# Routed experts: turns of 128 and 64 slots in alternation, and the next tokens cast and split by two engines

## What was changed

The eight turns become four pairs: a turn of 128 slots, then one of 64. The experts keep the room that their rank gives them; only their order is new (ranks 0, 4, 1, 5, 2, 6, 3, 7). So a large turn now gathers 64 rows for the turn that follows and a small one 128, with a low part of full width. In the small turns the cast of the next tokens moves from VectorE to ScalarE, and the four banks are taken at tiles 31, 33, 35 and 37 of the turn, between weight tiles, where VectorE took all four at tile 31. The loops run over three pairs, with the last pair outside the loop. `NATIVE` is empty, so `whole` is never true.

```diff
+def token_pair(j):
+    i, odd = divmod(j - TOKENS_FROM, 2)
+    return i if odd == 0 and 0 <= i < KT // 2 else None
+NATIVE = ()
...
-                    with pe.Fori(0, LARGE) as e:
-                        turn(e, False)
+                    with pe.Fori(0, PAIRS - 1) as p:
+                        turn(large_turn(p))
+                        turn(small_turn(p))
                     pe.wait_ge(routing_ready, 1)
                     overflow = pe.value_load(extra_flag[0:1, 0:1], min_val=0, max_val=1)
-                    with pe.Fori(LARGE, N_EXP) as e:
-                        turn(e, True)
+                    turn(large_turn(PAIRS - 1))
+                    turn(small_turn(PAIRS - 1))
...
-                kind, m = "s_" if e >= LARGE else "", HALF if e + 1 >= LARGE else P
+                kind, m = ("s_", P) if e % 2 else ("", HALF)
...
+                    def token_high(i):
+                        done(("s_gather", i))
+                        bank = pair(banks["v"][(g.took["s_gather", i] - 1) % 4], 2, P)
+                        act.activation(xe_high[:, 2 * i:2 * i + 2, :], bank, ACT.Copy).then_inc(g.x_high, 1)
...
                             round_hidden(CHUNKS - 1)
+                        elif token_pair(j) is not None:
+                            token_high(token_pair(j))
...
+                step.then(dve.tensor_scalar(turn_back, rank, float(LARGE) - 0.5, -float(N_EXP - 1), ALU.is_gt, ALU.mult))
...
+                step.now(dve.scalar_tensor_tensor(turn_at, rank, 2.0, turn_back, ALU.mult, ALU.add))
+                step.then(dve.tensor_tensor(holds, eight(turn_at, 1), eight(iota8, 2), ALU.is_equal))
...
+                    def token_low(e, i):
+                        dve.wait_ge(g.x_high, 5 + e * (KT // 2) + i + 1)
+                        bank, s = pair(bank_in(("s_gather", i)), 2, P), slice(2 * i, 2 * i + 2)
+                        took_it(dve.tensor_tensor(xe_low[:, s, :], bank, xe_high[:, s, :].bitcast(F32), ALU.subtract))
...
-                        elif j == GATE_UP + 3:
-                            transposed_tokens(e, done, "s_gather", True)
+                        elif token_pair(j) is not None:
+                            token_low(e, token_pair(j))
...
-                with dve.Fori(0, LARGE - 1) as e:
-                    expert(e, True)
+                with dve.Fori(0, PAIRS - 1) as p:
+                    expert(large_turn(p), True)
+                    small_expert(small_turn(p), True)
```

More of the change, by code:

```diff
@@ L93, with __init__, whole, parts @@
 EXP_MARKS = 2 * CHUNKS + DOWN - 1
+TOKENS_FROM = GATE_UP + 3
+def token_pair(j):
+    i, odd = divmod(j - TOKENS_FROM, 2)
+    return i if odd == 0 and 0 <= i < KT // 2 else None
+PAIRS = N_EXP // 2
+NATIVE = ()
+PAIR_PARTS = 2 * EXP_TILES - len(NATIVE)
+class Turn:
+    def __init__(self, e, parts_before, pair, small):
+        self.e, self.parts_before, self.pair, self.small = e, parts_before, pair, small
+    def whole(self, j):
+        return self.small and j in NATIVE
+    def parts(self, j):
+        return self.parts_before + j + 1 - (sum(i <= j for i in NATIVE) if self.small else 0)
+    def following(self):
+        if self.pair is None:
+            return plain_turn(self.e + 1)
+        return large_turn(self.pair + 1) if self.small else small_turn(self.pair)
+def large_turn(p):
+    return Turn(p * 2, p * PAIR_PARTS, p, False)
+def small_turn(p):
+    return Turn(p * 2 + 1, p * PAIR_PARTS + EXP_TILES, p, True)
+def plain_turn(e):
+    return Turn(e, e * EXP_TILES, None, False)
 class Groups:
@@ L393, in two_blocks @@
         turn_place, turn_share = turn_place_all[:, :, 0:N_EXP], pairs_of(32)
-        rank_key, rank, excess, order_f = (std_row[:, 8 * i:8 * i + 8] for i in range(4))
+        rank_key, rank, excess, order_f, turn_back, turn_at = (std_row[:, 8 * i:8 * i + 8] for i in range(6))
         def by_rank(a):
@@ L561, in wait_used, with rows_added @@
                 eng.wait_ge(used, count + (e - 1) * per)
[L563 to L567, removed]
+        def rows_added(pair, small):
+            return pair * 48 + 16 * (CLEARS + (1 if small else 0))
         block = ctx.enter_context(nc.Block())
@@ L930, in gather, with turn @@
                         g.end(mm, (key, i))
-                def turn(e, small):
+                def turn(t):
+                    e, small = t.e, t.small
                     g.begin_turn(e)
@@ L956, in split, with unsplit @@
                     def split(j, rows_):
-                        pe.wait_ge(g.split, e * EXP_TILES + j + 1)
+                        pe.wait_ge(g.split, t.parts(j))
                         return (a.rearrange("p (k n) -> p k n", k=rows_) for a in (high_tile(j), low_tile(j)))
+                    def unsplit(j, rows_):
+                        pe.wait_ge(g.raw_loads[j % RING], g.loaded_before + 16 * (j // RING + 1) + e * (16 * EXP_TILES // RING))
+                        return raw_tile(j).rearrange("p (k n) -> p k n", k=rows_)
                     def mark(mm):
@@ L989, in turn @@
                             for half in range(2):
-                                high, low = split(4 * c + 2 * n_ + half, KT // 2)
+                                j = 4 * c + 2 * n_ + half
+                                if t.whole(j):
+                                    whole = unsplit(j, KT // 2)
+                                else:
+                                    high, low = split(j, KT // 2)
                                 for i in range(KT // 2):
                                     k = half * (KT // 2) + i
-                                    if small:
+                                    if t.whole(j):
+                                        mm = pe.matmul(bank, xe_high[:, k, :].bitcast(F32), whole[:, i, :], start=(k == 0), stop=(k == KT - 1))
+                                    elif small:
                                         mm = both(bank, xe_high[:, k, :], high[:, i, :], low[:, i, :], k == 0, k == KT - 1)
@@ L1011, in turn @@
                             halves.append(g.begin("a", (down_, 1)))
-                        high, low = split(GATE_UP + d, 2)
+                        if t.whole(GATE_UP + d):
+                            whole = unsplit(GATE_UP + d, 2)
+                        else:
+                            high, low = split(GATE_UP + d, 2)
                         for i in range(2):
@@ L1016, in turn @@
                                 n_ = slice(h * 512, (h + 1) * 512)
-                                if small:
+                                if t.whole(GATE_UP + d):
+                                    mm = pe.matmul(halves[h], he_pairs[:, f, :].bitcast(F32), whole[:, i, n_], start=(f == 0), stop=(f == ET - 1))
+                                elif small:
                                     mm = both(halves[h], he_pairs[:, f, :], high[:, i, n_], low[:, i, n_], f == 0, f == ET - 1)
@@ L1056, in experts @@
                 if n == 0:
-                    with pe.Fori(0, LARGE) as e:
-                        turn(e, False)
+                    with pe.Fori(0, PAIRS - 1) as p:
+                        turn(large_turn(p))
+                        turn(small_turn(p))
                     pe.wait_ge(routing_ready, 1)
                     overflow = pe.value_load(extra_flag[0:1, 0:1], min_val=0, max_val=1)
-                    with pe.Fori(LARGE, N_EXP) as e:
-                        turn(e, True)
+                    turn(large_turn(PAIRS - 1))
+                    turn(small_turn(PAIRS - 1))
                 else:
                     with pe.Fori(0, N_EXP) as e:
-                        turn(e, False)
+                        turn(plain_turn(e))
                 g.close_turns(N_EXP)
@@ L1490, in _ @@
             overflow = ranked_experts(G)
-            sp.wait_ge(y_done, rows_added(N_EXP - 1))
+            sp.wait_ge(y_done, rows_added(PAIRS - 1, True))
             sp.wait_ge(group_done, G.after["s_gather", KT // 2 - 1] + (N_EXP - 1) * G.in_turn)
@@ L1576, in _ @@
                     if half.start:
-                        pool.wait_ge(y_done, rows_added(e) + 16)
+                        pool.wait_ge(y_done, rows_added(e // 2, True) + 16)
                     pool.indirect_dma_start(out=y_tokens, out_offset=bass.IndirectOffsetOnAxis(ap=put_at[0:half.stop - (half.start or 0), :], axis=0), in_=ye[half, :],
@@ L1852, in took_it, with round_tile, small_expert @@
                     ins.then_inc(g.took_sems["a"], 1)
-                def round_tile(e, j):
-                    wait_used(act, g, e, j)
-                    act.wait_ge(g.raw_loads[j % RING], g.loaded_before + 16 * (j // RING + 1) + e * (16 * EXP_TILES // RING))
+                def round_tile(t, j):
+                    if t.whole(j):
+                        return
+                    wait_used(act, g, t.e, j)
+                    act.wait_ge(g.raw_loads[j % RING], g.loaded_before + 16 * (j // RING + 1) + t.e * (16 * EXP_TILES // RING))
```

(84 more changed lines are left out.)

## The computation

```python
def swiglu(x, w_gate, w_up, w_down):
    return (jax.nn.silu(x @ w_gate) * (x @ w_up)) @ w_down

def moe_swiglu(xn, w_router, w_gate, w_up, w_down):
    ...
    top_vals, top_idx = lax.top_k(logits, TOP_K)
    top_w = jax.nn.softmax(top_vals, axis=-1)
    combine = jnp.sum(jax.nn.one_hot(top_idx, N_EXPERTS, dtype=jnp.float32) * top_w[..., None], axis=1)
    ...
    for e in range(N_EXPERTS):
        y = y + combine[:, e:e + 1] * swiglu(xt, w_gate[e], w_up[e], w_down[e])
    return y.reshape(bsz, s, d)
```

## Where the time went without the edit

| | us |
|---|---|
| median of three runs | 2574.0 |
| the profiled execution / its span | 2571.94 / 2570.2 |
| TensorE busy | 2382.2 (93%) |
| VectorE busy | 2010.0 (78%) |
| ScalarE busy | 1257.7 (49%) |
| VectorE's low parts of expert tiles (L2574, 336 tiles) | 763.6, 2288 ns each |
| ScalarE's casts of expert tiles (L1858, 332 tiles) | 635.2, 1917 ns each |

### Its profile

The page is one execution under the profiler, slowest core; times in us unless marked ns, Lnnn a source line. Parts: engine busy times, 40 slices in busy tenths (PEclk is TensorE's granted clock), DMA queues, the critical chain, the costliest instruction groups (busy, mean ns, idle before and its releaser), DMA issues.

```text
span 2570.2 us, 32438 instructions
## 1 busy us (share of the span) xinstructions
PE 2382.2 (93%) x12064; PEld 1861.2 (72%) x12064; DVE 2010.0 (78%) x3035; ACT 1257.7 (49%) x1302; POOL 287.4 (11%) x305
## 2 busy tenths in 40 slices
PE   9999999999999999999899898999999997867776
PEld 8899999899788888877677677988985543323232
DVE  5866754864988998989999998666668887887875
ACT  2554332363777777878888886316421111111111
POOL 0000000000000000000000000000013443333341
PEclk9999999999999999999999999999999998999899
DMA  8454654541899999999999997431769999999997
GB/s 246 156 189 133 196 193 140 164 159 68 331 369 379 378 380 372 383 373 416 414 415 407 417 414 261 150 99 44 251 248 420 421 421 421 422 422 421 422 421 299
DMA packets 238446, 786.10 MB, mean 306 GB/s; under 512 B 24368, under 2 KB 154544, under 8 KB 162288
## 3 DMA queue, kind: packets, MB, share of 16 engines
q1 hardware_dynamic: 198000, 504.46, 53.1%
q0 software_dynamic: 39184, 276.58, 26.4%
q10 hardware_dynamic: 1136, 3.43, 0.3%
HBM read 777.08 MB, written 7.34 MB: 305 GB/s over the span
## 4 chain that ended last, share of the span: by engine, by line
PE 62%; DMA 21%; DVE 8%; issue 4%; ACT 4%; POOL 0%; DVEq 0%; ACTq 0%; SPq 0%
DMA dense_weights<-in_peer_rows,work 14%; DMA weight_tiles<-in_moe_tiles 7%; PE banks L862 7%; PE banks L864 7%; PE banks L863 7%; PE banks L1327 6%; PE banks L728 5%; PE banks L682 5%; PE banks L683 5%; PE banks L686 5%; PE banks L660 4%; DVE weight_tiles_low L2574 3%; ACT weight_tiles_high L1858 2%; PE banks L592 1%; PE banks L968 1%
## 5 line engine op out<-in xcount | busy, mean ns | idle before, releaser
L2574 DVE TENSOR_TENSOR weight_tiles_low<-weight_tiles,weight_tiles_high 128x2048 fp32r<-128x2048 f32 x336 | 763.6, 2288 | 75.1 <-ACT weight_tiles_high L1858 70.5
L1858 ACT ACTIVATE weight_tiles_high<-weight_tiles 128x2048 fp32r<-128x2048 f32 x332 | 635.2, 1917 | 144.4 <-DMA weight_tiles<-in_moe_tiles 141.3
L1327 PE MATMUL banks<-dense_weights,work 128*128 128x512 f32 x888 | 411.5, 613 | 57.3 <-DVE work L3105 56.9
L1327 PEld LDWEIGHTS banks<-dense_weights,work 128*128 128x128 f32 x888 | 171.3, 197 | 286.2 <-issue 195.3
L3095 DVE CUSTOM_DVE_ANT_0 dense_weights<-dense_weights,banks 128x1024 f32<-128x1024 f32 x222 | 266.6, 1218 | 68.2 <-DMA dense_weights<-in_peer_rows,work 67.2
L2206 DVE TENSOR_TENSOR weight_tiles_low<-weight_tiles,weight_tiles_high 128x2048 fp32r<-128x2048 f32 x93 | 212.2, 2289 | 129.2 <-ACT weight_tiles_high L1623 128.9
L2120 ACT ACTIVATE work<-work,small 128x2 f32<-128x2 f32 x129 | 38.1, 295 | 539.9 <-DVE work L3095 539.6
L1599 POOL DMA_INDIRECT dense_weights<-in_peer_rows,work x222 | 209.1, 942 | 584.8 <-DVE work L3051 312.1
L968 PE MATMUL banks<-weight_tiles_high,gathered_parts 128*128 128x512 f32 x448 | 184.1, 411 | 27.0 <-DVE weight_tiles_low L2574 26.3
L1623 ACT ACTIVATE weight_tiles_high<-weight_tiles 128x2048 fp32r<-128x2048 f32 x93 | 177.4, 1909 | 57.8 <-PE banks L864 29.5
L682 PE MATMUL banks<-weight_tiles_high 128*128 128x256 f32 x800 | 188.1, 280 | 3.1 <-issue 3.1
(11 more groups left out here) (507 smaller groups left out, 4470.5 us busy)
## 6 DMA issues: line engine op xcount, KB each, us to landing
weight_tiles<-in_moe_tiles SPq DMA_DIRECT2D x336, 1024.0 KB, 7.6
weight_tiles<-in_w_in SPq DMA_DIRECT2D x38, 1024.0 KB, 5.6
weight_tiles<-in_w_xkv SPq DMA_DIRECT2D x16, 1024.0 KB, 5.7
weight_tiles<-in_ffn_w_gate SPq DMA_DIRECT2D x11, 1024.0 KB, 5.3
weight_tiles<-in_ffn_w_up SPq DMA_DIRECT2D x11, 1024.0 KB, 5.3
weight_tiles<-in_ffn_w_down SPq DMA_DIRECT2D x11, 1024.0 KB, 4.9
weight_tiles<-in_w_xq SPq DMA_DIRECT2D x8, 1024.0 KB, 5.1
weight_tiles<-in_w_xo SPq DMA_DIRECT2D x8, 1024.0 KB, 5.2
```

The costliest lines, as they stand in the source:

```text
L1327: mm = pe.matmul(halves[half], diag[(first + j) % 8], pair_row(first + j)[:, 1, half * 512:(half + 1) * 512], start=False, stop=end and j ...
L1858: act.activation(high_tile(j), raw_tile(j), ACT.Copy).then_inc(g.high, 1)
L2574: dve.tensor_tensor(low_tile(j), raw_tile(j), high_tile(j).bitcast(F32), ALU.subtract).then_inc(g.split, 1)
```

## Forecast, written ahead of the run

Large turns were taken as bound by TensorE (119.5 us), small ones by the weights, not under VectorE's 101 us. Boundaries +9, casts -2, and an unsized share of the first turn's extra 3 us made about +3: 2577 us, range 2556 to 2589.

## Timing with the edit

New time over old: 1.0033, so close to no change.

The changed kernel takes 2581.22 us (median of 8 runs, 2579.23 to 2583.6) against 2574.57 us for the kernel before (8 runs): a ratio of 1.0033, 95% interval 1.0023 to 1.0042. It is slower. The profiled execution took 2580.7 us, its span is 2579.0 us.

The account below looks back on a forecast made before the run.

Parts of the forecast that it names:

- A large turn is bound by TensorE, a small one by the weights: Large turns: TensorE busy for all 119.5 us, DMA at 375 GB/s; small turns: DMA share full at 411 to 414 GB/s.
- The first small turn behind a large one took 110 us, the next 107, so a large turn banks nothing: Large-to-small boundary in the trace before: small turn took 110 us against the next one's 107, so no gain from alternation.
- +9 us of the three new boundaries: Three other small turns, each now behind a large one, would cost about 3 us more each.
- -2 of the casts: Small turns: moving four casts off VectorE saves about 2 us in all, only where VectorE ends last.
- The argument from VectorE's count: First small turn: VectorE issued exactly one turn's 74 operations, as in the large turn, so no stock was used or built.
- The move of the casts saves 0.6 us a turn, about 2 us in all: VectorE in small turns: four casts of about 0.28 us leave; four subtractions grow from about 0.29 towards 0.43 us.
- the change of loops: First small turn: some of its extra 3 us may belong to this, which comes once anyway.
- the step from there to +3: Sum of the terms: +9 and -2, with an unsized part of the first turn's extra 3 us, taken as about +3.
- The strongest way to the other side: Small turns: the ring carries a lead of some tiles in, VectorE bounds at 101 us, time falls to about 2557 us.

## Looking back

### Why the time fell into the forecast's range, and the reasons for it did not hold

**The main cause.** The new order, with the casts moved, makes the kernel faster; the loops that it brings make it slower by more. With the turns in pairs, each engine's loop body holds two turns. At every jump back TensorE stood still for 4.78 and 5.14 us, and then worked at a granted clock of 0.50 (1.2 GHz) for 3 to 4 us: two such jumps cost 9.9 us of idle time and about 4 us in the large turns behind them. With the three looped pairs written out on TensorE, ScalarE and VectorE, and nothing else changed, the kernel took 2565.9 us, 0.9975 of the kernel before, where the changed kernel is at 1.0033 of it. With them written out on TensorE alone the ratio was 1.0000: its gaps were gone, but now it waited 3.3 us in the second and in the third large turn for low parts, behind a standstill of 2.7 us at ScalarE's own jump. With them written out on ScalarE and VectorE alone it was 1.0016, not clear of the changed kernel, and TensorE's gaps of 4.78 and 4.74 us stayed. What VectorE's loop costs by itself was not tried. The old order with two turns in TensorE's loop bodies, and no alternation, showed gaps of 1.85 and 6.07 us at its jumps and a ratio of 1.0017.

The traces support that the standstill is the fetch of instructions: over two looped large turns the kernel before moved no packet on instruction queue q8, and one looped pair of the changed kernel moved 10 packets of 16 KB. In all six standstills of TensorE, over three kernels with two turns in its loop body, it went on 1.70 to 1.89 us after the end of such a packet. Written-out code moves them too (9 in a pair), but without a standstill, so what costs is the packet that has to be waited for after a jump. The Trainium skill says so too, in "Runtime: NRT & Kernel Launch", section "Instruction fetch mechanics": a taken branch to something outside what an engine holds forces a fetch before execution goes on. The traces agree, with 4.7 to 5.1 us a jump in the paired loops and a packet ending in each of these standstills. The length at which a body stops fitting was not tried.

**"A large turn is bound by TensorE, a small one by the weights": right.** Large turns stayed at 119.5 us wherever TensorE was fed, and small ones at a full DMA share and 411 GB/s.

**"The first small turn behind a large one took 110 us, the next 107, so a large turn banks nothing": wrong, and the step that failed.** The ends of turns had been read from ScalarE's copies of the down product. In the first small turns those come some 4.6 us after TensorE has ended, so the first one was made too long by about that much; the next one's 107 was cut nearly 2 us ahead of its copies and made too short. From TensorE's own first product of each turn the first took 105.87 us, and those behind a small turn 108.32 to 108.94. The forecast made +9 us of the three new boundaries and -2 of the casts. Measured, the four small turns add up to 421.9 us without the gaps against 431.6 before, -9.7 us, and to 423.0, -8.6 us, with all three loops written out. How much of it is the order alone stays open: with the casts put back on VectorE, and ScalarE and VectorE still looped, it was -4.7. The argument from VectorE's count (74 operations in either window) fell with the window: cut at TensorE, it is 73 operations and 96.68 us of work behind a large turn, 75 and 102.17 us behind a small one. So VectorE had less left to do behind a large turn, which fits a stock that a large turn leaves.

**"The move of the casts saves 0.6 us a turn, about 2 us in all": not refuted, and not settled.** With the alternation and TensorE's pairs written out, putting the four casts back on VectorE, in one row as before, lengthened the four small turns from 420.5 to 426.9 us, 1.6 us a turn. But the second and third large turn became 5.9 us shorter, so that the kernel took 2576.26 us in place of 2574.36: 1.9 us more, within the noise. ScalarE and VectorE were looped in both, with ScalarE's standstill in those large turns; the casts were not put back with all loops written out. Which part is the spreading over four places between weight tiles was not tried either.

**The loops: one hint, no price.** The forecast mentioned the change of loops as something that comes once anyway, and gave the new, longer bodies no cost. That missing term of +14 us (9.9 of gaps, 4.0 in the large turns) is what turned the sign; with the loops written out on all three engines the eight turns took 907.5 us, 11.2 less than in the changed kernel. That forecast and result met was luck: -9.7 and +13.9, with 0.9 us less in the first large turn, make +3.3 us in the eight turns, where other terms had led to +3. Those terms, +9 and -2, make +7 as they stand, and the step from there to +3 was given no size. The chances said little besides: faster, within 0.2% and slower had 0.33, 0.35 and 0.32, and slower came.

**"The strongest way to the other side: VectorE becomes the bound at 101 us and the time falls to 2557."** The direction is what the change shows without its loops, though less of it: small turns of 105 to 107 us and 2565.9 us. VectorE did not become the bound there; it was busy for 99 of 105.7 us in the small turn of the second pair.

**What stays open.** In the profiled executions the eight turns are 3.3 us longer than before, while the medians differ by 6.65 us and the two spans by 8.8. The rest lies ahead of the experts (2.4 us) and behind them (3.1 us), in stages whose code is the same. Over the seven profiled executions of this study the experts start at 649.3 to 653.8 us and the stretch behind them takes 1003.5 to 1008.1 us, so such a difference can come without the change; that it is no part of it isn't shown.

### What to carry to other kernels

Before merging two loop bodies into one, ask on every engine whether the longer body can still be run again without being fetched: an idle stretch put down to "issue" right at the jump, and packets on the instruction queues inside the loop, say that it can't, and writing the few passes out on every engine tells the price. Packets alone don't: written-out code has them too, without the stretch. When one engine's standstill is taken away, look for the next one's behind it; here the time that TensorE lost at its jump kept it from feeling ScalarE's. And cut a stage at the engine whose time is at stake: an eviction engine that lags by 4.6 us in one kind of turn and not in the other can turn the sign of a comparison.

### What was not expected of the hardware

After standstills of 4.78 and 5.14 us TensorE's granted clock was 0.50 for 3.2 and 4.0 us when it came back, and the large turns behind them were 1.7 and 2.1 us longer, so that each jump cost nearly 2 us more than its gap. ScalarE paid 2.58 to 2.91 us at its jump wherever its body held two turns, in which it has only some 145 busy instructions by the profile's counts (76 and 69 in a small and a large turn); with one turn in the body it had 0.02 us before the same table load. And inside its loop it loaded its tables twice for every pair (1283 ns each), as it had for every large turn in the kernel before; the loads were absent from the second pair on when the pairs were written out.
